# Order of squares, weight splits and norm scaling in two output projections, and the first two units of a convolved FFN multiplied together

**Profile.** One profiled execution on the slowest core, in us unless ns is written; L12 is line 12 of the kernel. 1 busy time (PEld: TensorE's weight loads), 2 busy tenths in 40 slices (PEclk: granted clock), 3 DMA queues, 4 the chain that ended last, 5 costly groups with the idle time before them and its releaser, 6 DMA issues.

```text
span 1726.4 us, 29017 instructions
## 1 busy us (share of the span) xinstructions
PE 1659.5 (96%) x10776; PEld 1483.9 (86%) x10776; DVE 1225.8 (71%) x2006; ACT 952.5 (55%) x1638; POOL 7.1 (0%) x16
## 2 busy tenths in 40 slices
PE   7999999999999999998999999989999999899997
PEld 6888897898888888886888889868999888789986
DVE  6677666677777777676677766667787666577875
ACT  6555554565555555557565554455665444456653
POOL 1000000000000000000000000000000000000000
PEclk9999999999999999999999999999999999999999
DMA  7554563255546554551355456314544653235452
GB/s 285 193 176 152 191 221 125 90 203 194 185 149 212 193 192 152 193 184 56 105 197 193 165 170 248 110 40 182 194 173 148 215 220 111 86 122 193 157 168 91
DMA packets 47505, 286.32 MB, mean 166 GB/s; under 512 B 5885, under 2 KB 6653, under 8 KB 24369
## 3 DMA queue, kind: packets, MB, share of 16 engines
q1 hardware_dynamic: 45216, 278.94, 45.9%
q10 hardware_dynamic: 1808, 5.39, 0.8%
q0 software_dynamic: 384, 0.68, 0.1%
HBM read 283.94 MB, written 1.05 MB: 165 GB/s over the span
## 4 chain that ended last, share of the span: by engine, by line
PE 88%; DVE 6%; ACT 4%; issue 1%; DMA 0%; ACTq 0%; SPq 0%; DVEq 0%
PE ps_gemm L175 34%; PE ps_gemm L182 31%; PE ps_gemm L183 16%; DVE s_wlo L90 2%; ACT s_whi L81 1%; PE ps_s L911 1%; PE ps_gemm L942 1%; ACT s_work L964 1%; PE ps_sum L223 1%; PE ps_gemm L911 0%; DMA s_wraw<-in_stream_dram 0%; PE ps_gemm L932 0%; PE ps_sum L863 0%; PE ps_t L932 0%; DVE s_xn L316 0%
## 5 line engine op out<-in xcount | busy, mean ns | idle before, releaser
L90 DVE TENSOR_TENSOR s_wlo<-s_wraw,s_whi 128x1024 fp32r<-128x1024 f32 (+3 forms) x602 | 623.1, 1077 | 376.3 <-ACT s_whi L81 376.3
L81 ACT ACTIVATE s_whi<-s_wraw 128x1024 fp32r<-128x1024 f32 (+3 forms) x600 | 531.7, 934 | 393.6 <-PE ps_gemm L183 202.9
L182 PE MATMUL ps_gemm<-s_xr,s_whi 128*128 128x512 f32 x1408 | 492.5, 396 | 1.0 <-DVE s_work L637 1.0
L183 PE MATMUL ps_gemm<-s_xr,s_wlo 128*128 128x256 f32 x1408 | 391.6, 278 | 0.0
L175 PE MATMUL ps_gemm<-s_xr,s_whi 128*128 128x256 f32 x2128 | 387.8, 285 | 3.4 <-DVE s_xr L326 1.7
L182 PE MATMUL ps_gemm<-hid_r,s_whi 128*128 128x512 f32 x1056 | 370.8, 394 | 2.9 <-DVE hid_r L600 2.9
L175 PEld LDWEIGHTS ps_gemm<-s_xr,s_whi 128*128 128x128 f32 x2128 | 332.2, 192 | 8.6 <-issue 6.1
L182 PEld LDWEIGHTS ps_gemm<-s_xr,s_whi 128*128 128x128 f32 x1408 | 264.2, 188 | 64.6 <-issue 2.2
L175 PE MATMUL ps_gemm<-s_xr,s_wlo 128*128 128x256 f32 x1064 | 301.0, 283 | 0.0
L183 PE MATMUL ps_gemm<-hid_r,s_wlo 128*128 128x256 f32 x1056 | 294.7, 279 | 0.0
L183 PEld LDWEIGHTS ps_gemm<-s_xr,s_wlo 128*128 128x128 f32 x1408 | 264.8, 188 | 0.1
(11 more groups left out here) (381 smaller groups left out, 1500.9 us busy)
## 6 DMA issues: line engine op xcount, KB each, us to landing
s_wraw<-in_stream_dram SPq DMA_DIRECT2D x177, 1024.0 KB, 4.8
s_wraw<-in_stream_dram SPq DMA_DIRECT2D x96, 704.0 KB, 4.1
s_wraw<-in_stream_dram SPq DMA_DIRECT2D x16, 768.0 KB, 4.3
s_wraw<-in_stream_dram SPq DMA_DIRECT2D x16, 512.0 KB, 3.4
s_room<-in_o_bias_dram ACTq DMA_DIRECT2D x1, 3072.0 KB, 11.9
s_room<-in_mem_dram SPq DMA_DIRECT2D x4, 256.0 KB, 6.0
s_x<-in_x_dram SPq DMA_DIRECT2D x1, 1024.0 KB, 12.3
s_room<-in_e_alibi_dram ACTq DMA_DIRECT2D x1, 1024.0 KB, 5.9
```

What stands on the lines that cost most here:

```text
L81: c.act.activation(c.whi[:, slot, s], c.wraw[:, raw, s], ACT.Copy).then_inc(c.hi_ready, 1)
L90: last = c.dve.tensor_tensor(c.wlo[:, slot, s], c.wraw[:, raw, s], c.whi[:, slot, s].bitcast(F32), ALU.subtract)
L182: pe.matmul(bank, w_hi, x_both, start=k == 0, stop=False)
L183: return pe.matmul(left, w_lo, x_hi, start=False, stop=k == ks - 1)
```

**Old kernel.**

| | us |
|---|---|
| median of the 3 runs shown | 1729.79 |
| lowest and highest of them | 1725.6, 1733.93 |
| the profiled execution | 1728.21 |
| its span, first to last instruction | 1726.4 |

**Task.**

```python
h = even_mixer(rms_norm_2(x, ev_pre_g), ...)          # ends in  ... @ w_out
x = x + rms_norm_2(h, ev_post_g)                      # the post norm
...
def conv_ffn(h, w_up, conv_w, conv_b, w_down):
    u = causal_dwconv(h @ w_up, conv_w, conv_b)
    gate, up = jnp.split(u, 2, axis=-1)
    return (jax.nn.silu(gate) * up) @ w_down
h = conv_ffn(rms_norm_2(x, ffn_pre_g), ...)
x = x + rms_norm_2(h, ffn_post_g)
```

**Patch.** In the two output projections that have a post norm, the calls that split weights move: ACT's from the head of a turn of the loop to the foot of the turn before, and with `ks` of 4 (mix_o) DVE's likewise, with the half split of the unit after the projection behind the last tile. DVE adds the squares of a turn before it multiplies its tiles by the gains. In the convolved FFNs, PE waits for the weights of the first two units, then takes each of the 8 input tiles through both units before it goes to the next.

```diff
--- ffn_pe
+    def first_two():
+        pe.wait_ge(c.lo_ready, u0 + 2)
+        pe.wait_ge(c.bank_free, g0 - 2)
+        for k in range(KD):
+            pe.wait_ge(c.xlo_ready, cnt.xn + k + 1)
+            for j in range(2):
+                bank = c.ps_gemm[:, (g0 + j) % 4, :]
+                for half in range(2):
+                    last = mm3(pe, bank[:, half * T:(half + 1) * T], *block(c, u0 + j, half * KD + k),
+                               c.xhi[:, k, :], c.xlo[:, k, :], k == 0 and half == 0, k == KD - 1, skip=True)
+                if k == KD - 1:
+                    last.then_inc(c.unit_done, 1)
-    up(0, None)
-    up(1, None)
+    if wide:
+        up(0, None)
+        up(1, None)
+    else:
+        first_two()
--- project_act
+    wide, final = min(per, 2), u0 + (KD - 1) // per
+    if src is not c.x:
+        split_below(split_hi, c, cnt, u0 + 3)
     for n in range(0, KD, wide):
         u = u0 + n // per
-        split_below(split_hi, c, cnt, u + 3 if u < u0 + (KD - 1) // per else u + 2)
+        if src is c.x:
+            split_below(split_hi, c, cnt, u + 3 if u < final else u + 2)
...
+        if src is not c.x:
+            split_below(split_hi, c, cnt, min(u + 4, final + 2))
--- project_dve
-        split_below(split_lo, c, cnt, min(u + 3, last + 1) if post is not None else u + 3 if u < last else u + 2)
-        if post is not None and u == last:
-            split_lo_half(c, last + 1, 0)
+        if post is None:
+            split_below(split_lo, c, cnt, u + 3 if u < last else u + 2)
+        else:
+            split_below(split_lo, c, cnt, min(u + 3, last + 1) if ks > 4 else u0 + 3)
+            if ks > 4 and u == last:
+                split_lo_half(c, last + 1, 0)
...
             c.dve.wait_ge(c.sq_ready, cnt.sq + n + wide)
+            for k in range(n, min(n + wide, KD - 1)):
+                add_squares(c, cnt, k, k == 0, 0)
             for k in range(n, n + wide):
                 ins = c.dve.tensor_scalar(c.xn2[...], bank[...], c.gains[:, post + k:post + k + 1], None, ALU.mult)
             ins.then_inc(c.bank_free, 1)
-            for k in range(n, min(n + wide, KD - 1)):
-                add_squares(c, cnt, k, k == 0, 0)
             cnt.out += 1
+            if ks == 4:
+                split_below(split_lo, c, cnt, min(u + 4, last + 1))
+                if u == last:
+                    split_lo_half(c, last + 1, 0)
             continue
```

More of the change, by code:

```diff
@@ L1206, in project_act @@
     per = OUT_TILES[ks]
-    wide = min(per, 2)
+    wide, final = min(per, 2), u0 + (KD - 1) // per
+    if src is not c.x:
+        split_below(split_hi, c, cnt, u0 + 3)
     for n in range(0, KD, wide):
         u = u0 + n // per
-        split_below(split_hi, c, cnt, u + 3 if u < u0 + (KD - 1) // per else u + 2)
+        if src is c.x:
+            split_below(split_hi, c, cnt, u + 3 if u < final else u + 2)
         bank = bank_of(c, cnt.out)
```

**Estimate beforehand.** PE, busy for 96% of the span, was taken as the bound. Stalls +6.3, clock +3.4 and mix_o −1.9 gave +7.8 us: 1736.0 on the profiled execution, 1737.6 us on the median's footing; range 1731 to 1742.

**After the run.** About level: a run takes 0.45% more time than it did.

The changed kernel takes 1737.55 us (median of 12 runs; 1729.6 for the kernel before, also of 12). The ratio is 1.0045, with a 95% interval of 1.0031 to 1.0058: 7.8 us more, between 5.4 and 10.0. The forecast was 7.8 us more. The profiled execution has a span of 1735.4 us, 9.0 more than before.

What follows compares the result with a forecast made beforehand.

Steps and rivals of the forecast that it cites:

- What bounds the kernel: Whole kernel: PE busy for 96% of the span; first FFN unit not starved, busy 5.74 of 5.80 us.
- The stall: Third unit of each convolved FFN: PE waits 3.15 us for weights, as both slots stay held; +6.3 us for two.
- No second hole: Fourth unit of the convolved FFNs: its split ends near 1210.3, PE wants it at 1212.15, so no further wait.
- The clock behind it: After each stall PE runs at half rate, costing 1.7 us each; +3.4 us, bounds 0 and 5.6.
- the short kind of stretch: Half-rate work after a PE idle, as seen in the mixers: 3.30 us at clock 0.50, costing 1.7 us.
- The rival with the clock up: After the FFN stalls the clock doesn't fall: +4.4 us in all, 1734.2 us; chance 0.15.
- the one with the long stretch: Long half-rate stretch after both FFN stalls, 2.8 us each: +10.0 us in all, 1739.8 us; chance 0.13.
- `project_act`: ACT in both output projections: the moved call leaves the instruction sequence unchanged; cost nothing, late squares stay late.
- mix_e: First projection's post norm: sums start 0.40 us earlier, end doesn't move; 0, up to 1.7 us if the clock fell.
- mix_o: Second projection's post norm: scaling by the inverse starts at 1514.2 instead of 1516.08; −1.9 us, bounds −0.2 to −2.0.
- The sum: Whole kernel: 6.3 + 3.4 − 1.9 = +7.8 us, so 1737.6 us on the median's footing.

Runs made afterwards that it cites:

- pair_alone: The kernel before with only the first two units of the convolved FFNs multiplied together, both projections as before; ratio 1.0050 to the kernel before.
- pair_half: The changed kernel with only the first 4 input tiles interleaved, the other 4 through unit one, then unit two; ratio 1.0009 to the kernel before.
- pair_filled: The changed kernel with 6 busy matmuls (results not used) between the pair and the third unit; ratio 1.0031 to the kernel before.
- squares_really_ahead: The kernel before with ACT's late squares ahead of its split, DVE's adds ahead of scalings, 8 busy matmuls in the projections; 1724.2 us, ratio 0.9970.
- projections_alone: The kernel before with only the two output projections changed, FFNs as before; ratio 0.9991 to the kernel before.
- adds_alone: The kernel before with only DVE's adds ahead of the gain scalings, both projections; one execution, post norms 14.32 us (mix_e) and 15.24 us (mix_o).
- half_moved_alone: The kernel before with only mix_o's half split moved behind the last tile; one execution, post norms 13.09 us (mix_e) and 16.65 us (mix_o).

**Why the prediction was right, point by point.**

**What bounds the kernel.** PE was not starved in the first unit, and the pair runs at the same pace as two single units: right; the edit in the FFNs had no gain to give.

**The stall.** 3.15 us was forecast. The third unit starts 14.64 us after the first matmul instead of 11.58: 3.06 us, in both FFNs, released by L90 as said. Of the chain's terms, ACT's start to DVE's end took 3.45 us (3.46 forecast), and PE began 0.06 us after DVE's end, not 0.15. Shown by pair_alone (it belongs to that edit) and pair_half (it moves by what the slot's release moves). No second hole followed at the fourth unit.

**The clock behind it.** 1.7 us per stall was forecast, the short kind of stretch. It was 4.65 − 3.06 = 1.59 us, in all four such stalls profiled (two in the changed kernel, two in pair_alone). pair_filled shows that the idle is its cause. The rival with the clock up and the one with the long stretch did not occur. The Trainium skill's rule of thumb on idle gaps ("TensorE: Matmul & The Clock Gate", section "HAM oscillation — how this bites in real kernels"), by which this term would be nothing, does not hold for this stall of 2.89 us.

**`project_act`.** No change, as forecast: in the changed kernel ACT's 2.01 us split still stands ahead of the squares for which DVE waits 1.89 us. squares_really_ahead shows what a real move brings: with it the post norm of mix_o is 3.58 us shorter than before, where the changed kernel's edits give 2.09 at best.

**mix_e and mix_o.** The mechanisms were right, the sizes not in the execution profiled. mix_e was taken at 0, with up to 1.7 us if the clock fell; in the changed kernel's profile it fell, +1.34 us. mix_o was taken at −1.9; the first scaling comes 2.09 us earlier, but half rate in the group sums gives 1.26 back, leaving −0.83. Where the group sums ran at full rate (projections_alone, pair_filled) the two are +0.1 and −2.09, the latter 0.1 beyond the bound of −2.0. What failed is that the clock behind the norm sums was treated as a tail of the bounds; it is common. In mix_e, with the idle of 2.43 to 2.44 us that the edit makes, the group sums ran at half rate in three profiles (the changed kernel, pair_half, adds_alone) and not in two (projections_alone, pair_filled); with the 2.04 to 2.05 us of the order before they did so in none of three (before, pair_alone, half_moved_alone). In mix_o the clock fell in all five profiles with the whole edit, and what this cost hung on the place: 1.26 us on the group sums (the changed kernel and pair_half), nothing on the norm sums and busy matmuls (projections_alone and pair_filled), 0.7 us with 9 busy matmuls.

**The sum.** 2 × 3.06 + 2 × 1.59 = 9.3 for the FFNs, and between −2.0 and +0.5 for the projections, so +7.3 to +9.8 by the traces; measured +7.8 (5.4 to 10.0). That the forecast is met to the tenth is luck. The stalls were taken 0.4 us too long in all, and the projections' −1.9 lies near the good end of what the profiles show: the means of the table's rows with these edits and 5 busy matmuls behind the norm sums are +0.8 in mix_e and −1.45 in mix_o (−1.15 against pair_alone's 16.66), so an estimate by them is 9.3 + 0.8 − 1.45 = +8.65. How often the group sums run at half rate over many executions was not measured, so the mean of that term stays open.

**What to carry to other kernels.**

Before you interleave the first users of a double buffer, ask when the first slot comes free: here PE lost nothing by waiting for input, and holding both slots to the end laid a whole split chain bare. Write an order edit out instruction by instruction: moving a call from the head of a turn to the foot of the turn before can leave the queue exactly as it was, and the late step is then still there to be moved. A hole on PE costs its length and, when the clock falls, more behind it, so price both, and ask which work the low clock will meet: on matmuls whose results nobody waits for it cost nothing here.

**What the runs showed of the hardware.**

The same idle of 2.43 us ahead of the same sums was followed by a clock of 0.50 in three profiles (four matmuls in 2.04 us) and by 1.00 in two (1.10 us). The four stalls of 2.89 us (two in the changed kernel, two in pair_alone) were each followed by a mean clock of 0.59 to 0.68 in the 3.0 us from the third unit's first matmul, and an idle of 0.73 us at the same place by 1.00. Filling the stall until 0.30 us were left kept the clock at 1.00. A term that hangs on an idle of 2 to 2.5 us has no single size in one profile.
